# Latent attention: rotary halves exchanged by transfers between SBUF rows instead of permutation products on TensorE

## The diff under test

The products with the permutation are gone from both the keys and the queries of latent attention. ScalarE, having copied the raw rows to SBUF, issues four transfers of 32 rows of 2 KB each from SBUF to SBUF, into a new tile, and VectorE reads that tile where it read PSUM. The PSUM area of the raw queries is given back by ScalarE's copy, where VectorE's first product gave it back.

```diff
@@ -269,7 +269,7 @@
 
         mlp_m = cut(("relu", 2 * PAIR), ("scaled", 2 * PAIR))
         mla_m = cut(("v", 4 * T), ("rkv", T), ("pt", ATT), ("p", ATT), ("k_wide", PAIR), ("q_raw", T), ("rope", T),
-                    ("k_raw", T), ("q_hi", 4 * T), ("q_lo", 4 * T))
+                    ("k_raw", T), ("q_hi", 4 * T), ("q_lo", 4 * T), ("q_swapped", T), ("k_swapped", T))
 
         k_wide, q_raw, k_raw = mla_m["k_wide"], mla_m["q_raw"], mla_m["k_raw"]
         q_from = 8 * T + 2 * ATT + PAIR
@@ -360,7 +360,8 @@
         p_ready = sem("p_ready")
         o_hi_done = sem("o_hi_done")
         q_hi_done = sem("q_hi_done")
-        q_raw_done = sem("q_raw_done")
+        q_swapped = sem("q_swapped")
+        k_swapped = sem("k_swapped")
         rope_done = sem("rope_done")
         rope_hi_done = sem("rope_hi_done")
         k_hi_done = sem("k_hi_done")
@@ -721,24 +722,11 @@
                 def rope_queries(n):
                     wh, wl = (w.rearrange("p (k n) -> p k n", k=3) for w in unit(0, UNIT))
                     claim(1)
+                    jobs["mla", j, "queries area", n] = c.now("area1")
                     for k in range(3):
                         mm = product(bank(1), (wh[:, k, 2 * NOPE:], wl[:, k, 2 * NOPE:]), (UHI[k], ULO[k]), k == 0, k == 2)
                     mm.then_inc(unit_done, 1)
                     used("rope", n)
-
-                def swap_queries(n):
-
-                    c.add("q_raw")
-                    pe.wait_ge(q_raw_done, c.now("q_raw"))
-                    swap_rows(bank(1, 1), 0, q_raw).then_inc(psum_done, 1)
-                    summed("swap", n)
-
-                def swap_keys():
-                    claim(2)
-                    c.add("rows")
-                    pe.wait_ge(rows_ready, c.now("rows"))
-                    swap_rows(bank(2, 1), 0, k_raw).then_inc(psum_done, 1)
-                    summed("swap keys")
 
                 def latent_sums():
 
@@ -862,9 +850,7 @@
                 pe.wait_ge(area_free[1], c.at("area1"))
                 nope_queries(0)
                 rope_queries(0)
-                swap_keys()
                 latent_sums()
-                swap_queries(0)
                 keys(0)
                 key_scales()
                 values(0, 0, 2)
@@ -874,7 +860,6 @@
                 scores(0)
                 rope_queries(1)
                 keys(1)
-                swap_queries(1)
                 transposes(0)
                 values(1, 0)
                 weighted(0)
@@ -887,7 +872,6 @@
                 weighted(1)
 
                 scores(2)
-                swap_queries(2)
                 keys(2)
                 values(2, 0)
                 transposes(2)
@@ -901,7 +885,6 @@
                 weighted(3)
 
                 scores(4)
-                swap_queries(3)
                 keys(3)
                 values(3, 0)
                 transposes(4)
@@ -1352,9 +1335,9 @@
                                             ).then_inc(area_free[0], 1)
 
                 def key_rope():
-                    done("swap keys")
                     dve.wait_ge(area_free[2], jobs["mla", j, "tables area"])
-                    nc.vector.tensor_tensor(rope, bank(2, 1), sin[:, :], ALU.mult).then_inc(area_free[2], 1)
+                    dve.wait_ge(k_swapped, 64 * (j + 1))
+                    nc.vector.tensor_tensor(rope, mla_m["k_swapped"], sin[:, :], ALU.mult)
                     link(nc.vector.tensor_tensor(k_raw, k_raw, cos[:, :], ALU.mult))
                     nc.vector.tensor_tensor(k_raw, k_raw, rope, ALU.add).then_inc(rope_done, 1)
 
@@ -1390,8 +1373,8 @@
 
                 def query_rope(n):
 
-                    done("swap", n)
-                    nc.vector.tensor_tensor(rope, bank(1, 1), sin[:, :], ALU.mult).then_inc(area_free[1], 1)
+                    dve.wait_ge(q_swapped, 64 * (PAIRS * j + n + 1))
+                    nc.vector.tensor_tensor(rope, mla_m["q_swapped"], sin[:, :], ALU.mult)
                     link(nc.vector.tensor_tensor(q_raw, q_raw, cos[:, :], ALU.mult))
                     nc.vector.tensor_tensor(q_raw, q_raw, rope, ALU.add).then_inc(rope_done, 1)
 
@@ -2043,11 +2026,23 @@
                     done("nope", n)
                     nc.scalar.activation(chunk(q_hi, 2 * (n % 2), 2), area(0), ACT.Copy).then_inc(q_hi_done, 1)
 
+                def swap_halves(to, rows, swapped):
+
+                    for at in range(0, P, ROPE):
+                        for a, b in ((at, at + 32), (at + 32, at)):
+                            act.dma_start(to[a:a + 32, :], rows[b:b + 32, :]).then_inc(swapped, 16)
+
+                def swap_keys():
+                    act.wait_ge(rows_ready, j + 1)
+                    swap_halves(mla_m["k_swapped"], k_raw, k_swapped)
+
                 def query_raw(n):
 
                     done("rope", n)
                     need(act, heads_ready, PAIRS * j + n)
-                    nc.scalar.activation(q_raw, bank(1), ACT.Copy).then_inc(q_raw_done, 1)
+                    nc.scalar.activation(q_raw, bank(1), ACT.Copy).then_inc(area_free[1], 1)
+                    act.wait_ge(area_free[1], jobs["mla", j, "queries area", n])
+                    swap_halves(mla_m["q_swapped"], q_raw, q_swapped)
 
                 def rope_ready():
                     c.add("rope")
@@ -2109,6 +2104,7 @@
                     done("weighted", i)
                     nc.scalar.activation(OHI[i], bank(3, 1), ACT.Copy).then_inc(o_hi_done, 1)
 
+                swap_keys()
                 query_hi(0)
                 query_raw(0)
                 key_rope_hi()
```

## What the kernel has to compute

```python
def _rope(x, positions, rot_dim):
    half = rot_dim // 2
    ...
    xr = x[..., :rot_dim].astype(jnp.float32)
    x1, x2 = xr[..., :half], xr[..., half:]
    rot = jnp.concatenate([x1 * cos - x2 * sin, x2 * cos + x1 * sin], axis=-1).astype(x.dtype)
    return jnp.concatenate([rot, x[..., rot_dim:]], axis=-1)

def _mla(h, positions, w_in, q_norm, kv_norm, w_uq, w_ukv, w_o):
    proj = h @ w_in
    c_q, c_kv, k_rope = jnp.split(proj, [MLA_Q_LORA, MLA_Q_LORA + MLA_KV_LORA], axis=-1)
    q = (_rmsnorm(c_q, q_norm) @ w_uq).reshape(B, S, MLA_HEADS, MLA_NOPE + MLA_ROPE)
    q_nope = q[..., :MLA_NOPE]
    q_rope = _rope(q[..., MLA_NOPE:], positions, MLA_ROPE)
    ...
    k_rope = _rope(k_rope[:, :, None, :], positions, MLA_ROPE)[:, :, 0, :]
    ...
        s = (jnp.einsum('bqhd,bkhd->bhqk', q_nope[:, s0:e], k_nope[:, :e])
             + jnp.einsum('bqhd,bkd->bhqk', q_rope[:, s0:e], k_rope[:, :e])).astype(jnp.float32) * scale
    ...
```

## The kernel as it stood

| what | value |
|---|---|
| time, median of 3 runs | 2156.65 us (2154.78 to 2157.03) |
| profiled execution | 2155.57 us, span 2153.8 us |
| TensorE matmul (PE) busy | 2087.7 us (97%) |
| VectorE (DVE) busy | 1169.2 us (54%) |
| ScalarE (ACT) busy | 814.1 us (38%) |
| GpSimd (POOL) busy | 175.5 us (8%) |
| chain that ended last | PE 87%, DVE 7%, ACT 4%, issue 1% |
| DMA | 188.00 MB, mean 87 GB/s |

### Its profile

The page is one execution under the profiler, slowest core; times in us unless marked ns, Lnnn a source line. Parts: engine busy times, 40 slices in busy tenths (PEclk is TensorE's granted clock), DMA queues, the critical chain, the costliest instruction groups (busy, mean ns, idle before and its releaser), DMA issues.

```text
span 2153.8 us, 25099 instructions
## 1 busy us (share of the span) xinstructions
PE 2087.7 (97%) x9834; PEld 1715.6 (80%) x9834; DVE 1169.2 (54%) x1359; ACT 814.1 (38%) x1154; POOL 175.5 (8%) x192
## 2 busy tenths in 40 slices
PE   8999999999989999999996999999999999999997
PEld 6778888888867888888884788888887778888886
DVE  6766543434878644444657564444466655434344
ACT  6554322313466423223335342322335643232231
POOL 5001000000110100004200010000420001000000
PEclk9999999999999999999998999999999999999998
DMA  6012322233223332222230122223231123322321
GB/s 184 26 59 81 105 95 96 93 97 98 79 71 105 98 97 94 94 96 98 91 98 21 59 94 95 95 97 97 99 102 33 39 78 108 97 96 92 97 97 40
DMA packets 113168, 188.00 MB, mean 87 GB/s; under 512 B 14912, under 2 KB 26048, under 8 KB 113088
## 3 DMA queue, kind: packets, MB, share of 16 engines
q1 hardware_dynamic: 112752, 186.83, 27.0%
q10 hardware_dynamic: 336, 0.07, 0.0%
HBM read 184.78 MB, written 2.10 MB: 87 GB/s over the span
## 4 chain that ended last, share of the span: by engine, by line
PE 87%; DVE 7%; ACT 4%; issue 1%; DMA 0%; SPq 0%; DVEq 0%; ACTq 0%
PE psum L531 27%; PE psum L533 27%; PE psum L532 27%; ACT arena L2094 1%; PE psum L835 1%; DVE w_lo L1138 1%; PE psum L822 1%; DVE arena L1447 1%; PE psum L675 1%; DVE small L1433 1%; ACT w_hi L1887 0%; ACT arena L2329 0%; DMA x<-in_x 0%; DVE small L1764 0%; PE psum L1037 0%
## 5 line engine op out<-in xcount | busy, mean ns | idle before, releaser
L1138 DVE TENSOR_TENSOR w_lo<-w_raw,w_hi 128x1024 fp32r<-128x1024 f32 x345 | 427.8, 1245 | 826.8 <-ACT w_hi L1887 825.9
L1887 ACT ACTIVATE w_hi<-w_raw 128x1024 fp32r<-128x1024 f32 x345 | 364.3, 1060 | 996.7 <-PE psum L533 996.4
L531 PE MATMUL psum<-h_hi,w_hi 128*128 128x512 f32 x1384 | 546.8, 395 | 5.1 <-DVE w_lo L1138 5.1
L533 PE MATMUL psum<-h_hi,w_lo 128*128 128x512 f32 x1384 | 540.0, 390 | 0.0
L532 PE MATMUL psum<-h_lo,w_hi 128*128 128x512 f32 x1384 | 539.9, 390 | 0.0
L531 PE MATMUL psum<-u_hi,w_hi 128*128 128x512 f32 x1336 | 526.3, 394 | 8.5 <-ACT arena L2209 7.2
L533 PE MATMUL psum<-u_hi,w_lo 128*128 128x512 f32 x1336 | 521.8, 391 | 0.0
L532 PE MATMUL psum<-u_lo,w_hi 128*128 128x512 f32 x1336 | 521.7, 391 | 0.0
L531 PEld LDWEIGHTS psum<-h_hi,w_hi 128*128 128x128 f32 x1384 | 260.7, 188 | 62.5 <-DVE w_lo L1138 6.0
L532 PEld LDWEIGHTS psum<-h_lo,w_hi 128*128 128x128 f32 x1384 | 260.6, 188 | 56.6 <-issue 3.4
L533 PEld LDWEIGHTS psum<-h_hi,w_lo 128*128 128x128 f32 x1384 | 260.4, 188 | 54.6
(11 more groups left out here) (241 smaller groups left out, 1393.0 us busy)
## 6 DMA issues: line engine op xcount, KB each, us to landing
w_raw<-in_mlp_w SPq DMA_DIRECT2D x256, 512.0 KB, 3.7
w_raw<-in_mla_w_o SPq DMA_DIRECT2D x16, 512.0 KB, 3.5
w_raw<-in_lru_w_in SPq DMA_DIRECT2D x16, 512.0 KB, 4.0
w_raw<-in_swa_w_in SPq DMA_DIRECT2D x12, 512.0 KB, 3.7
w_raw<-in_mla_w_ukv SPq DMA_DIRECT2D x8, 512.0 KB, 4.3
w_raw<-in_lru_w_out SPq DMA_DIRECT2D x8, 512.0 KB, 3.5
w_raw<-in_swa_w_o SPq DMA_DIRECT2D x8, 512.0 KB, 3.5
w_raw<-in_mla_w_in SPq DMA_DIRECT2D x7, 512.0 KB, 3.8
```

The source lines that it names most:

```text
L531: nc.tensor.matmul(out, stat[0], mov[0], start=start, stop=False, skip_group_check=skip)
L533: return nc.tensor.matmul(out, stat[1], mov[0], start=False, stop=stop, skip_group_check=skip)
L1138: nc.vector.tensor_tensor(w_lo[:, to], w_raw[:, to], exact(w_hi[:, to]), ALU.subtract).then_inc(w_ready, 1)
L1887: nc.scalar.activation(w_hi[:, to], w_raw[:, to], ACT.Copy).then_inc(w_hi_done, 1)
```

## Forecast, written ahead of the run

The prediction took TensorE to alternate between computing and waiting for a chain over VectorE and ScalarE. Per layer it summed 0 + 0.5 - 0.6 us, about nothing, giving 2156.3 us with a range of 2151 to 2162 us.

## On the chip

Change in run time: +0.57%.

The changed kernel takes 2169.02 us (median of 4 runs, 2167.44 to 2171.26) against 2156.84 us for the kernel before (4 runs, 2154.78 to 2157.90): 12.2 us slower, a ratio of 1.0057 with a 95% interval of 1.0044 to 1.0071. The profiled execution took 2167.44 us.

What follows compares the result with a forecast made beforehand.

Steps and rivals of the forecast that it cites:

- the third and fourth pair: Last two query pairs of each latent attention, exchanged ahead of transposes: 0.3 us gained for each instead of 0.87.
- the head: Start of each latent attention: TensorE waits for VectorE anyway, swapped keys land near 52.2 us against 52.41, so 0.
- the second pair: Second query pair's rotation: VectorE starts about 1 us later, half covered by ScalarE's other work, 0.5 us lost per layer.
- the price of an issue: Starting transfers from ScalarE: some tenths of a us for four issues, counted within the landing time of the keys.
- The product of the second pair: TensorE's removed exchange for the second query pair: the per-layer sum, 0 + 0.5 - 0.6, holds no separate gain for it.
- The strongest way to slower: Transfers sharing engines with weight loads take 4.9 us, giving 2163.7 us; chance of slower by over 0.2% was 0.22.
- the 8.7 us of the products: Ten removed products on TensorE, 10 x 0.87 us if TensorE alone set the end; most expected not to arrive.

## Review

### Why the prediction was wrong

The prediction was 2156.3 us, no change to speak of, from 2151 to 2162 us. The kernel took 2169.02 us, 12.2 us more than before.

**The main cause: issuing the transfers holds ScalarE, 0.61 us for each.** An exchange was four transfers, and the four issues took 2.45 us of ScalarE's queue, in front of work on the chain. With the same issues added to the kernel before, into a tile that nothing reads, the time rose from 2156.13 to 2163.10 us; the stretches in which the third and fourth pair are exchanged, measured on TensorE from the transposes of one head's probabilities to those of the next, grew from 13.65 and 13.63 to 15.51 and 15.50 us, exactly as in the changed kernel. With one transfer of the same bytes in place of four, which does not exchange the halves, the time was 2154.75 us, level with the kernel before. By the traces of the two kernels, 7.9 us of the loss stand in the head of the attention (the keys and the first pair, up to the key scales on TensorE) and in the third and fourth pair, where ScalarE is held; 3.6 us in the second pair, whose last transfer is issued behind three others; the small rest is a lower clock in one place (0.7 us lost) and a product that is gone in another (0.6 us gained).

**The step that failed: the price of an issue.** The sum allowed "some tenths" for four issues, and only as a delay of the landing. It measured 2.45 us, and it is also time for which everything behind the issues in ScalarE's order stands still. The profile before had the price at hand for another engine: SyncE's issues of weight loads last 0.37 to 0.49 us each in its timeline. The Trainium skill, "DMA: Bandwidth & Descriptors", section "Issuing engines are not separate DMA queues", says that the time the sequencer needs to start a DMA is "usually small relative to the DMA itself". Here the trace differs: one issue took 0.61 us of the 2.0 us from issue to landing, nearly a third, and four in a row took longer than a landing. The measurement decides.

**The third and fourth pair: forecast a gain of 0.3 us each, lost 1.86 and 1.87 us each.** The prediction looked only at the removed product; the data did land in time. It did not ask what ScalarE does next: it makes the high part of a weight, VectorE waits for that to make the low part, and the maxima of the next head, from which its probabilities are made, stand behind it in VectorE's order. Before the change VectorE stood idle for 0.75 us ahead of those maxima, so of the 2.57 us for which ScalarE was held about 1.8 came through. The forecast gain was not there either: with products and transfers both left out these stretches took 13.65 us as before, and a new wait of 0.76 us stood on TensorE.

**The second pair: right in kind, 0.5 us forecast, 1.77 us measured.** The halves land late for the rotation, as said; but the last transfer is issued behind three others, and the rotation began 3.9 us after ScalarE's copy (75.99 to 79.88 us) where 3.4 us were reckoned. With the product gone TensorE also reached its transposes sooner behind the copy, so against them the rotation came 2.3 us later (79.88 - 77.09 instead of 76.84 - 76.35); about 0.5 us of that was covered by ScalarE's other work, as forecast (in the kernel before, ScalarE came to the rotated queries only at 79.45 us, 0.6 us after they were ready). The loss is mostly issue time: the three issues ahead of the last transfer took 1.8 us, and with one transfer in place of four the stretch took 14.81 us, 0.24 us more than before, although that transfer took 2.3 us to land. Issuing the four from SyncE spared ScalarE, but left this pair at 16.30 us, and the kernel at 2159.11 us.

**The head: 0 forecast, 0.2 us lost.** The keys did land in time: their four issues ran beside ScalarE's weight parts, and not behind them as reckoned, and VectorE began the rotation 0.16 us behind the start of ScalarE's copy of the raw queries, against 0.86 us before, without a wait for the landing. The issues for the first pair, 52.68 to 55.13 us, then kept ScalarE from the rotated keys, which were ready at 54.22 us. Without that the head takes 6.47 us instead of 7.17 (one transfer), so a gain of 0.7 us, which the prediction had put at nothing, was turned into a small loss.

**The product of the second pair: no gain in the sum, 0.6 us gained in one layer and none in the other.** From the key scales to the first transposes the kernel before took 17.63 and 17.59 us in its two layers, the changed one 17.64 and 17.00 us. In the first layer TensorE had waited 2.91 us ahead of the key scales, where it waited 0.94 us before, and its granted clock was then 0.50 from 60 to 62 us; in the second layer, behind 2.90 us, it stayed at 1.00. With products and transfers both left out it fell in both layers, and the stretch took 17.63 and 17.60 us.

**The strongest way to slower had the right sign and the wrong reason.** It let the transfers take 4.9 us through sharing with weight loads and came to 2163.7 us. They landed in 2.0 us.

**That most of the 8.7 us of the products would not arrive was right.** With neither products nor transfers the kernel took 2154.48 us against 2156.13 us.

The places add up to 5.7 us in the first layer and 5.9 us in the second, 11.6 us together, where the spans of the two profiled executions differ by 11.7 us. In the second layer 0.7 us of that stand in a stretch without an exchange, where the granted clock had fallen (below).

### What to carry to other kernels

Price a transfer at three places: the issue on the queue of the engine that starts it, the landing, and the engine's next instruction that has to wait behind the issue (what stands ahead of it goes on beside it); only the landing shows in a list of transfers, and busy time shows none of it. Where an exchange needs several transfers, count the issues before the bytes: ten times four of 64 KB cost 12 us here, and ten single ones of 256 KB, which do not exchange the halves, nothing that could be measured. And a product off TensorE is worth its time only if the next thing TensorE needs is ready by then; look at the wait behind it first.

### What was not expected of the hardware

Three things came out beside the question. An issue of ScalarE took 0.61 us for 32 rows of 2 KB, 0.47 us for 128 rows, and 0.60 us each when SyncE issued the same four of 32 rows (2.41 us for four), so the price did not grow with the bytes and was the same on both engines. The Trainium skill, "DMA: Bandwidth & Descriptors", section "Rules for kernel authors", advises one transfer of 128 partitions over two of disjoint halves because they share the same DMA engines. One transfer in place of four was better here too, 2154.75 us against 2169.02, though the price lay with the issues.

Issues do not stop the work that ScalarE has ahead of them. The four for the keys, 46.64 to 49.15 us, overlap its copies of two weight parts, which ended at 49.09 us; the next instruction behind them waited for TensorE anyway (0.92 us, as before), so these four held nothing up.

Waits of TensorE sometimes cost more than themselves. With the transfers issued by SyncE, TensorE stood idle for 1.87 us and then worked at a mean granted clock of 0.72 from 92 to 98 us: matmuls of 512 columns followed each other at 0.43 us, the lower level of 1.2 GHz, and at 0.23 us again, at 2.4 GHz, from about 96 us on. In the changed kernel the granted clock was 0.71 from 1696 to 1700 us, behind a wait of 2.08 us, and the stretch took 14.33 instead of 13.60 us; behind a wait of 2.09 us in the first layer it stayed at 1.00. Which waits bring the clock down is not shown here.
